# Matrix products with unread results added to TensorE's queue at eight stage borders and ahead of one fill

**Profiler page.** The page is one execution under the profiler, slowest core; times in us unless marked ns, Lnnn a source line. Parts: engine busy times, 40 slices in busy tenths (PEclk is TensorE's granted clock), DMA queues, the critical chain, the costliest instruction groups (busy, mean ns, idle before and its releaser), DMA issues. The chain is left out here.

```text
span 3603.2 us, 65354 instructions
## 1 busy us (share of the span) xinstructions
PE 3398.0 (94%) x27400; PEld 2007.0 (56%) x27400; DVE 2397.5 (67%) x4228; ACT 1236.1 (34%) x2169; POOL 313.5 (9%) x243
## 2 busy tenths in 40 slices
PE   7898989989999989988999998999999999999999
PEld 4477446666644567545776654555555555444444
DVE  3775788876653577588976754578888887533454
ACT  3353363535431244344534532122222222321002
POOL 0110100000000021110000000222222221000000
PEclk9999999999999999999999999999999999999999
DMA  4434113220052333312230032211111103213221
GB/s 154 133 100 147 46 35 92 80 104 12 10 191 94 105 114 110 108 36 87 82 107 10 10 141 79 53 48 48 48 42 45 43 23 107 76 47 117 84 97 47
DMA packets 302387, 280.43 MB, mean 78 GB/s; under 512 B 18688, under 2 KB 275072, under 8 KB 302096
## 3 DMA queue, kind: packets, MB, share of 16 engines
q1 hardware_dynamic: 302096, 276.26, 24.1%
HBM read 200.26 MB, written 72.81 MB: 76 GB/s over the span
## 5 line engine op out<-in xcount | busy, mean ns | idle before, releaser
L435 PE MATMUL ps<-hT,w_cols 128*128 128x512 f32 x448 | 196.0, 595 | 1.6 <-PEq L160 1.6
L3915 DVE SCALAR_TENSOR_TENSOR cv<-combos_odd,params,cv 128x1024 f32<-128x1024 f32 x120 | 177.4, 1479 | 2.7
L3915 DVE SCALAR_TENSOR_TENSOR combos_odd<-combos_odd,params 128x1024 f32<-128x1024 f32 x112 | 163.7, 1461 | 2.7
L4276 PE MATMUL ps<-hT,wr 128*128 128x512 f32 x360 | 161.7, 592 | 0.8 <-PEq L160 0.8
L435 PEld LDWEIGHTS ps<-hT,w_cols 128*128 128x128 f32 x448 | 84.1, 190 | 109.4 <-issue 109.3
L3891 POOL TENSOR_TENSOR Sp<-Sp,Rp 128x520 f32<-128x520 f32 (+1 forms) x56 | 94.8, 1692 | 496.3 <-DVE W L3995 496.3
L3549 PE MATMUL ps<-combos_even,wr 128*128 128x512 f32 x256 | 118.3, 605 | 1.7 <-ACT led_h L3785 1.7
L3632 PE MATMUL ps<-w_led,hT 128*128 128x128 f32 x1024 | 119.9, 277 | 0.0
L3632 PEld LDWEIGHTS ps<-w_led,hT 128*128 128x128 f32 x1024 | 116.8, 192 | 4.5 <-issue 3.8
L4276 PEld LDWEIGHTS ps<-hT,wr 128*128 128x128 f32 x360 | 68.3, 190 | 87.2 <-issue 87.2
L3365 PE MATMUL ps<-w_out_again,mT_again 128*128 128x512 f32 x256 | 115.2, 609 | 0.0
(11 more groups left out here) (1041 smaller groups left out, 7520.2 us busy)
## 6 DMA issues: line engine op xcount, KB each, us to landing
wr<-in_w_in SPq DMA_DIRECT2D x32, 512.0 KB, 4.0
w_led<-in_w_in SPq DMA_DIRECT2D x32, 512.0 KB, 5.2
w_cols<-in_w_in SPq DMA_DIRECT2D x30, 512.0 KB, 4.7
hT_hbm<-hT SPq DMA_DIRECT2D x2, 4096.0 KB, 13.9
hT<-hT_hbm SPq DMA_DIRECT2D x2, 4096.0 KB, 15.7
fh<-hT_hbm SPq DMA_DIRECT2D x16, 512.0 KB, 4.6
fh_again<-hT_hbm SPq DMA_DIRECT2D x16, 512.0 KB, 4.8
x<-in_x SPq DMA_DIRECT2D x8, 512.0 KB, 8.8
```

What stands on the lines that cost most here:

```text
L435: q = pe.matmul(ps[:, proj_bank(n, b), :], lhsT=wc[:, n % 3, k, :], rhs=hT[:, k, P + b * 512:P + (b + 1) * 512], start=(k == 0), stop=(k = ...
L3915: vec.scalar_tensor_tensor(out=cv[h % 2], in0=src, scalar=w, in1=cv[h % 2], op0=ALU.mult, op1=ALU.add).then_inc(*VEC(f"tap{h}_{n}"))
L4276: q = pe.matmul(ps[:, to, :], lhsT=a[:, k, :], rhs=b[:, k, :], start=(start and k == 0), stop=(k == 3), skip_group_check=True)
```

**Old kernel.**

| what | before |
|---|---|
| time, median of 3 runs (lowest to highest) | 3598.44 us (3598.09 to 3600.09) |
| profiled execution: its own time, its span | 3604.94 us, 3603.2 us |
| mean granted TensorE clock over the span | 0.976 |
| TensorE matmul busy | 3398.0 us, 94% |
| VectorE busy | 2397.5 us, 67% |
| ScalarE busy, GpSimd busy | 1236.1 us (34%), 313.5 us (9%) |
| matmuls | 27400 |

**Task.**

```python
for layer in range(2):
    h = rms_norm(x, norm_g[layer])
    cols = split_columns(h @ w_in[layer])
    y_gdn = gdn_branch(cols, ...)      # chunked gated delta rule, both directions
    y_mla = mla_branch(cols, ...)      # softmax attention of 6 heads
    y_rwkv = rwkv7_branch(cols, ...)   # decayed state, both directions
    mix = concatenate([y_gdn, y_mla, y_rwkv]) * silu(cols['gate'])
    x = x + mix @ w_out[layer]
x = rms_norm(x, final_norm_g)
# the second block, once
...
out = rmsnorm(x + merged @ w_out, final_g)
```

**Patch.** A helper `unread` issues n products of 128 x 512 from two constant tiles into a given bank of `ps`. No instruction reads these results, no semaphore is raised by them, and each bank is overwritten by the products that use it next. It is called in ten places, of which eight lie in code that runs once per layer: 110 products in all. Two calls have a new wait for a ScalarE step ahead of them.

```diff
+        def unread(pe, bank, n):
+            for _ in range(n):
+                pe.matmul(ps[:, bank, :], lhsT=ident, rhs=consts[:, 0:512], start=True, stop=True)
...
# RWKV stage, first in TensorE's queue
+                            unread(pe, RB, 9)
                             for s in range(4):
                                 for em in range(4):
                                     pairs(s, em)
...
# RWKV stage, last in the queue
                                 to_state(s)
                                 out_of_chunk(s)
+                            unread(pe, RB, 6)
...
# projection for the delta rule, last in the queue
                         third(NP - 1)
                         whole(0)
                         whole(1)
+                        pe.wait_ge(*ACT["ln4_1"])
+                        unread(pe, sum_bank(4, 1), 10)
...
# delta rule, ahead of the first fill
                                     if n == 0:
+                                        pe.wait_ge(*ACT["DT3_1"])
+                                        unread(pe, pair_of_banks("d3_1"), 6)
                                         pe.wait_ge(*VEC["AT3_1"])
...
# delta rule, first and last in the queue
+                            unread(pe, RB, 2)
                             diff(0, 0)
                             diff(0, 1)
...
                                 out_of_chunk(s)
+                            unread(pe, RB, 7)
...
# latents, last in the queue
                             turned(NT - 1)
+                            unread(pe, 1, 2)
...
# attention, last in the queue
                             weigh(NU // 2 - 1)
                             back(NU // 2 - 1)
+                            unread(pe, SCORES, 5)
...
# output projection, second layer alone
                         hidden_tile(NT - 2)
+                        if LAST:
+                            unread(pe, SUM_AT, 8)
                         hidden_tile(NT - 1)
...
# recurrence of the second block, first in the queue
+                    unread(pe, BANK_X, 8)
                     for h in range(KD):
```

**Forecast.** TensorE was taken to bound most of the kernel, with 94% of the span busy. 18 executed calls at 1.3 us net give 23 us; 3598 - 23 = 3575 us, shaded to 3577 us, range 3562 to 3593 us.

**After the run.** Run time went up by 0.54%.

The change made the kernel slower: 3619.97 us median of 6 runs (3611.37 to 3629.33) against 3600.81 us of 6 runs before (3598.09 to 3605.55; the three runs of the table of before are among them), a ratio of 1.0054 with a 95% interval of 1.0040 to 1.0067. The forecast was 3577 us, with 3562 to 3593 us as the range. The profiled executions are nearer to each other than the medians: their spans are 3603.2 us before and 3613.2 us after.

What follows compares the result with a forecast made beforehand.

Steps and rivals of the forecast that it cites:

- the price of a product: At the filled borders: 110 products at 595 ns are 65 us of TensorE time, most of it falling into idle time.
- overruns of up to 1 us: Calls of 6 to 10 products against idle stretches: some overrun, delaying the barrier or first real product by up to 1 us.
- the clock: Behind borders: keeping the granted clock up gives back at most about 2 to 3.5 us per border.
- 86 us of full clock: Over the whole span: the mean clock of 0.976 leaves 86 us of full clock ungranted, idle time included.
- the 1.3 us: At each of the 18 executed calls: 1.3 us net gain, dearer at stage ends, near nothing at RWKV's start.
- Its 23 us: Over the whole kernel: 18 executed calls at 1.3 us net each save 23 us.
- The way to the other side: Behind barriers: products start too late, run at half clock, delay each border about 1 us; 3616 us; slower: chance 0.07.
- a part would stay off the path: Behind the delta rule's border: part of the regained time is not gained, since VectorE, busy 3.00 of 3 us, sets the pace.

**Why the prediction was wrong: the fillers last longer than the idle stretches.**

**The main cause.** One unread product of 128 x 512 in float32 shows as two matmul records and holds TensorE for 0.91 us: 110 products were 220 records and 100.1 us of busy time. The calls thus ran past the moment at which the next real product could have started, and the sixteen stretches between real products that they fill grew from 71.5 to 112.5 us. With the same calls, waits and instructions, and products half as wide (54.4 us in all), those stretches were 74.1 us and the kernel took 3582.7 us, 18.9 us faster than before instead of 19.2 us slower. So with calls that cost 54.4 us, where the prediction had reckoned 65 us, the time lies in its range of 3562 to 3593 us.

**The step that failed: the price of a product.** The prediction took a product for 595 ns, the mean of one record, reckoned 65 us for the 110, and let a call of 6 to 10 products take 3.6 to 6.0 us against idle stretches of 3.5 to 6.8 us, with overruns of up to 1 us. Two rows of before said otherwise: 448 records of that shape were busy for 196.0 us, 0.44 us each, and the timeline counted "x2" where the code issues a single product of 512 columns (1.12 us from the start of its first record to the end of its second), which the prediction read as a pair of products. The right reckoning is 2 x 196.0 / 448 = 0.875 us, which gives 110 x 0.875 = 96 us, and 8.75 us for the call of ten, as measured, against 6.76 us of idle time. The stretches grew not by up to 1 us but by 1.7 to 4.3 us in thirteen of sixteen places, and by 5.3 us at the start of RWKV in the second layer. The Trainium skill, on the page "FP8 and Floating Point Precision", section "TensorE Precision Notes", lists four passes through the array for true FP32. If a pass takes one period of the clock for a column, four passes of 512 columns at 2.4 GHz are an estimate of 0.85 us from that page. The measured 8.75 us for ten products, 0.875 us each at a granted clock of 1.00, agrees with it.

**What an overrun costs.** A call at the end of a stage delays the barrier, and with it every engine: behind the ten products ahead of the delta rule the next stage began 0.71 us after TensorE's last unread product, and VectorE waited 4.94 us for the barrier instead of 1.39 us; with half-wide products TensorE itself waited 1.44 us, and VectorE 1.39 us as before. A call at the start of a stage, or ahead of the fill, stands in front of the first real product in the same queue. Both kinds cost: with all calls in place, full instead of half width cost 25.4 us at the ends of stages and 16.7 us at the other calls.

**The part that was right: the clock.** The mean clock went from 0.976 to 0.991, and the delta rule's first product took 1.02 us instead of 2.07 us. Of the 86 us of full clock that were not granted before (3603.2 x 0.024), 3613.2 x 0.009 = 33 us were left, and TensorE's time on real products fell from 3398.0 to 3361.5 us. The worth of this on the path is seen where the gaps are those of before: 3582.7 us with half-wide products at a clock of 0.990, and 3602.9 us with products of 32 columns, which keep the same queue and waits but let the clock fall (0.978). That is 20 us, or 1.1 us for each of the 18 executed calls, near the 1.3 us that the prediction had as the net of gain and price. Its 23 us are thus about the gain alone, and the price that it lacked is 41 us of longer stretches: 41 - 20 = 21 us, near the measured 19.2 us. The agreement is rougher than it looks, since the stretches are those of single profiled executions and the 19.2 us are a difference of medians; those two executions themselves are 10.0 us apart.

**The way to the other side.** The prediction named a slower outcome of 3616 us, near the measured 3620, but by another mechanism: products that start too late to hold the clock and run at half clock themselves. With all calls in place this happened at one place, the start of RWKV in the second layer, where the clock was 0.50 for 3.4 us and the nine products took 9.66 us instead of the 7.96 us of the first layer. In a kernel without the calls at the ends of stages it showed at the start of the delta rule too, where the two products took 3.75 us instead of 1.96. So that the 3616 us lie so near is luck.

**What stays open.** Some 54 us of full clock came back, idle time included; 36 us of it made the real products shorter, and about 20 us reached the end time. That a part would stay off the path the prediction had said: with half-wide products TensorE's idle time outside of the sixteen stretches is 143.9 us in the trace (3580.4 - 3362.4 of real products - 74.1), against 133.7 us before. Which waits took up these 10 us was not followed. The new kernel's runs also scatter more (18 us, against 7.5 us before). The scatter goes with the granted clock, 0.993 in the run of 3611.4 us and 0.988 in the one of 3628.4 us; why the clock differs from run to run is open.

**What to carry to other kernels.**

Before filling an idle stretch, price the filler by the busy time of its group divided by the products issued, not by the mean of one record: records overlap, and a float32 product here is two of them. Then compare the call with the gap from the last real product to the next one; at a barrier, the engine that is filled must still be the first to arrive. A filler that fits is worth what the clock gives back, here about 1 us for each call, and each microsecond of overrun eats one of them.

**What was not expected of the hardware.**

At the border to the delta rule, half of the busy time did as well. With ten products of 256 columns TensorE was busy for 4.48 us and then idle for 1.44 us, and the granted clock stayed at 1.00, as it did with 8.75 us of full-width products:

```profile
492.00:496.00 4.00, 3.03 (x15) 2.32 (x13) 2.97 (x4) 0.63 (x1) 0.00 (x0) 1.00 0.00 0
496.00:500.00 4.00, 3.53 (x12) 2.11 (x12) 1.91 (x3) 2.09 (x2) 0.00 (x0) 1.00 0.61 182
```

With ten products of 32 columns, 2.31 us followed by 3.60 us of idle time, it fell to 0.50. Over the whole kernel the mean clock was 0.990 with half width, 0.991 with full width and 0.978 with 32 columns. The Trainium skill's page "TensorE: Matmul & The Clock Gate", section "What's actually happening", says that the slow clock is the default and that activity lifts it; the 0.990 with half width and the 0.978 with 32 columns agree.
